# The first two query slabs of an input projection take x times the norm's weights, and the root is multiplied into their output

### Which function is being tuned?

```python
def rmsnorm(x, g):
    y = x * lax.rsqrt(jnp.mean(x * x, axis=-1, keepdims=True) + RMS_EPS)
    return y * g

# in each layer
h = rmsnorm(x, ffn1_norm)
x = x + 0.5 * swiglu(h, wg, wu, wd)          # d_ff = 2816
h = rmsnorm(x, mix_norm)
u = h @ w_in                                 # one combined projection
u_a, u_b, u_c, u_g = split(u)                # RWKV-7, short conv, attention, gates
q, k, v, qi, ki, wi = split(u_c)             # q: 512 columns, k: 256, v: 256, qi: 512, ki: 64, wi: 8
q = rope_partial(rmsnorm(q, q_norm)); ...    # attention, time mixing, convolution
x = x + merged @ w_out
h = rmsnorm(x, ffn2_norm)
x = x + 0.5 * swiglu(h, ...)
x = x + sigmoid(rmsnorm(x, ple_norm) @ ple_gate) * (p @ ple_proj)
```

### What was edited?

TensorE computes the four query tiles (two slabs) from x times the norm's weights, in the form that the feed-forward networks use, and runs the sums of squares after the fourth of the eight chunks of the first slab. VectorE makes the weighted chunks and their rests in the down projection, as each x chunk is done, and multiplies the reciprocal root into the four query tiles between its normalised chunks. ScalarE rounds the weighted chunks there, writes the squares elsewhere, and no longer copies the four query tiles out. All other slabs of the projection take the normalised chunks, as before. The two slab splits of ScalarE that stood between those copies now follow the norm.

```diff
+        fed["mix"] = fed["ffn1"]
...
# TensorE
-                norm()
+                def first_queries():
+                    low, rounded = fed["mix"]
+                    sums = draw()
+                    for s_ in range(2):
+                        s, tiles = slab3(), [draw(), draw()]
+                        for kk_ in range(DC):
+                            if s_ == 0:
+                                eng.wait_ge(*pe.after("h_ready"))
+                            for i in range(2):
+                                dense3(s, DC, 256, i, (rounded, low), "A", start=kk_ == 0, stop=kk_ == DC - 1, out=tiles[i], only=kk_)
+                                if kk_ == DC - 1:
+                                    last().then_inc(*pe.up("bankA_full"))
+                                    pe.mark("gate_full")
+                            if s_ == 0 and kk_ == DC - 5:
+                                for i in range(DC):
+                                    eng.wait_ge(*pe.after("squares"))
+                                    mm(sums[:, 0:T], C("ones"), (ob, oc)[i // 4][:, i % 4, :], start=i == 0, stop=i == DC - 1)
+                                last().then_inc(*pe.up("bankA_full"))
+                                pe.mark("sum_full")
+                        mark_free(1, True)
+
+                first_queries()
...
-                project(6, "h_ready")
+                project(4, "h_ready")
...
# ScalarE
+            def passed_on(n):
+                ac.skip("bankA_full", n)
+                state["A"] += n
+                ac.sent["bankA_free"] += n
...
                 for j in range(4):
                     split(2)
-                    square(2 * j)
-                    square(2 * j + 1)
+                    for i in (2 * j, 2 * j + 1):
+                        if next_name:
+                            feed(i, next_name)
+                        else:
+                            square(i)
                     split(1)
...
-                ffn()
+                ffn("mix")
                 norm()
-                for dst, n in ((q, 4), (k, 2), (v, 2), (qi, 4)):
+                passed_on(5)
+                split(2)
+                eng.wait_ge(*ac.after("q_scaled"))
+                for dst, n in ((k, 2), (v, 2), (qi, 4)):
...
# VectorE
-            def norm(gain, rounded=True):
-                inverse_root(take(), "bankV_free")
+            def norm(gain, queries=None):
+                if queries:
+                    eng.wait_ge(*ve.after("sum_full"))
+                    inverse_root(drawn_bank(), "bankA_free")
+                else:
+                    inverse_root(take(), "bankV_free")
                 for i in range(DC + 2):
+                    if queries and i in (4, DC + 1):
+                        queries(0 if i == 4 else 2)
                     if i < DC:
                         stt(h[:, i, :], x[:, i, :], pc(gain, i), rstd[:, :], ALU.mult, ALU.mult).then_inc(*ve.up("dve_step"))
                         ve.mark("h_chunk")
...
                     for i in (2 * j, 2 * j + 1):
                         stt(x[:, i, :], take()[:, 0:T], 0.5, x[:, i, :], ALU.mult, ALU.add).then_inc(*ve.up("bankV_free"))
                         ve.mark("x_ready")
+                        if next_name:
+                            feed(i, L, next_name)
+                    if next_name:
+                        low(2 * j, next_name)
+                        low(2 * j + 1, next_name)
                     split(1)
...
-                ffn()
+                ffn(L, "mix")
                 eng.wait_ge(*ve.next("params_in", 64))
-                norm("mix")
+
+                def queries(lo):
+                    for i in (lo, lo + 1):
+                        eng.wait_ge(*ve.after("gate_full"))
+                        tt(q[:, i, :], drawn_bank()[:, 0:T], rstd[:, :], ALU.mult).then_inc(*ve.up("bankA_free"))
+
+                norm("mix", queries)
+                ve.mark("q_scaled")
```

More of the change, by code:

```diff
@@ L1305, in norm, with ffn @@
                         embedded(4 + i, 5 + i)
-            def ffn():
+            def passed_on(n):
+                ac.skip("bankA_full", n)
+                state["A"] += n
+                ac.sent["bankA_free"] += n
+            def ffn(next_name=None):
                 root()
-                ac.skip("bankA_full", FC + 1)
-                state["A"] += FC + 1
-                ac.sent["bankA_free"] += FC + 1
+                passed_on(FC + 1)
                 for j in range(FC):
@@ L1760, in norm, with ffn @@
                         ve.mark("h_ready")
-            def ffn():
+            def ffn(L, next_name=None):
                 eng.wait_ge(*ve.after("sum_full"))
@@ L2316, in body @@
                         split(1)
-                ffn()
+                ffn(L)
                 norm("ple")
```

### What does the profiler show before the change?

The page is one execution under the profiler, slowest core; times in us unless marked ns, Lnnn a source line. Parts: engine busy times, 40 slices in busy tenths (PEclk is TensorE's granted clock), DMA queues, the critical chain, the costliest instruction groups (busy, mean ns, idle before and its releaser), DMA issues.

```text
span 2297.8 us, 38025 instructions
## 1 busy us (share of the span) xinstructions
PE 2158.0 (94%) x15048; PEld 1871.5 (81%) x15048; DVE 1370.0 (60%) x2156; ACT 809.4 (35%) x1149; POOL 242.1 (11%) x412
## 2 busy tenths in 40 slices
PE   7999889689999999999999989878899999999998
PEld 7999886235687799999999989843346878999998
DVE  5664468684443556765666644887844435566645
ACT  4333434224120334333543334332332213343333
POOL 1000002553100000000010000035341000000000
PEclk9999999899995999999999999988899959999999
DMA  6445433375500344545445544334563003444452
GB/s 260 177 166 175 142 124 102 109 224 174 177 1 22 112 167 144 184 165 183 150 159 196 174 165 149 123 97 137 170 209 140 20 22 129 165 166 165 166 180 79
DMA packets 118307, 331.30 MB, mean 144 GB/s; under 512 B 18225, under 2 KB 75698, under 8 KB 88050
## 3 DMA queue, kind: packets, MB, share of 16 engines
q1 hardware_dynamic: 97314, 282.11, 35.7%
q0 software_dynamic: 17248, 41.69, 6.0%
q10 hardware_dynamic: 3568, 5.07, 0.6%
HBM read 323.73 MB, written 5.07 MB: 143 GB/s over the span
## 4 chain that ended last, share of the span: by engine, by line
PE 76%; DVE 10%; SPq 7%; ACT 4%; issue 2%; DMA 1%; DVEq 0%; ACTq 0%
PE bank L519 74%; SPq L419 3%; DVE ring_r L1717 2%; SPq L390 2%; ACT arena_r L1274 2%; SPq L401 2%; PE bank L522 1%; DVE tmp L1818 1%; DVE rstd L1748 1%; DVE arena L2123 1%; DVE h L1755 0%; DVE h_r L1722 0%; DMA ring<-in_k 0%; DVE arena L2233 0%; DMA arena<-in_ki 0%
## 5 line engine op out<-in xcount | busy, mean ns | idle before, releaser
L519 PE MATMUL bank<-arena_r 128*128 128x288 f32 (+1 forms) x4016 | 995.6, 297 | 15.0 <-DVE h_r L1722 13.4
L519 PE MATMUL bank<-arena_r,ring_r 128*128 128x288 f32 x2992 | 883.5, 295 | 0.0
L519 PEld LDWEIGHTS bank<-arena_r 128*128 128x128 f32 (+1 forms) x4016 | 700.4, 189 | 22.0 <-DVE h_r L1722 18.1
L1717 DVE TENSOR_TENSOR ring_r<-ring,arena_r 128x2048 fp32r<-128x2048 f32 x216 | 490.0, 2288 | 265.0 <-ACT arena_r L1274 264.3
L519 PEld LDWEIGHTS bank<-arena_r,ring_r 128*128 128x128 f32 x2992 | 564.0, 188 | 0.0
L1274 ACT ACTIVATE arena_r<-ring 128x2048 fp32r<-128x2048 f32 x216 | 411.2, 1909 | 291.1 <-PE bank L519 273.5
L519 PE MATMUL bank<-h_r,arena_r 128*128 128x288 f32 x1360 | 404.5, 297 | 0.0
L519 PE MATMUL bank<-arena 128*128 128x128 f32 (+15 forms) x2344 | 313.5, 331 | 57.9 <-DMA arena<-in_ki 28.7
L519 PEld LDWEIGHTS bank<-arena 128*128 128x128 f32 (+8 forms) x2344 | 227.8, 190 | 129.4 <-issue 50.8
L519 PEld LDWEIGHTS bank<-h_r,arena_r 128*128 128x128 f32 x1360 | 257.9, 190 | 0.8
L519 PE MATMUL bank<-tmp_r,arena_r 128*128 128x288 f32 x832 | 246.2, 296 | 0.0
(11 more groups left out here) (301 smaller groups left out, 2076.9 us busy)
## 6 DMA issues: line engine op xcount, KB each, us to landing
ring<-in_w SPq DMA_DIRECT2D x230, 1024.0 KB, 4.9
ring<-in_v SPq DMA_DIRECT2D x128, 128.0 KB, 3.0
ring<-in_v POOLq DMA_DIRECT2D x128, 128.0 KB, 3.1
ring<-in_k SPq DMA_DIRECT2D x80, 128.0 KB, 3.5
ring<-in_k POOLq DMA_DIRECT2D x80, 128.0 KB, 3.5
arena<-in_k SPq DMA_DIRECT2D x48, 128.0 KB, 3.7
arena<-in_k POOLq DMA_DIRECT2D x48, 128.0 KB, 3.6
arena<-in_ki POOLq DMA_DIRECT2D x128, 32.0 KB, 2.0
```

Source lines behind the costliest of these rows:

```text
L519: state["last"] = nc.tensor.matmul(out, lhsT, rhs, start=start, stop=stop, skip_group_check=True)
L1717: tt(as_r(w_), w_, as_r(slab_r[:, m_ % ROUNDED, :]).bitcast(F32), ALU.subtract).then_inc(*ve.up("dve_step"))
```

### How long did it take before?

| | before |
|---|---|
| time, median of 3 | 2296.87 us (2295.74 to 2300.66) |
| the profiled execution, its own time | 2299.5 us |
| span of the profile | 2297.8 us |
| mean granted TensorE clock | 0.952 of full speed |
| TensorE matmuls busy | 2158.0 us (94%) |
| VectorE busy | 1370.0 us (60%) |
| ScalarE busy | 809.4 us (35%) |
| GpSimd busy | 242.1 us (11%) |
| chain that ended last | TensorE 76%, VectorE 10%, the queue of SyncE 7%, ScalarE 4% |

### What was predicted before the run?

TensorE was taken to bound the kernel almost everywhere except at this norm. 2 x (6.0 + 2.3) = 16.6 us off, less about 1 us for small waits, from 2296.9 us gives 2281 us, between 2277 and 2289.

### What happened to the run time?

The edit saved 0.79% of the run time.

The changed kernel takes 2279.94 us (median of 4, 2278.19 to 2281.69), against 2298.76 us for the kernel before in four runs taken for the comparison; the ratio is 0.9921, with a 95% interval of 0.9905 to 0.9938. In 25 later runs the kernel before had a median of 2296.76 us, with single ones from 2292.7 to 2302.15 us, so the best single figure for the gain is 2296.8 - 2279.9 = 16.8 us; that and the four-run figure of 18.8 us both lie inside the interval. One of the ten executions with one query slab (third experiment) took 2988.96 us at a mean granted clock of 0.644, in a slower state, and is left out of its median.

What follows compares the result with a forecast made beforehand.

Steps and rivals of the forecast that it cites:

- 6.0 us a layer in which TensorE stood idle behind the root: Norm between first feed-forward network and input projection: TensorE's idle wait after the sums, 6.0 us per layer, would be covered.
- 2.3 us in which its next tile ran slowly: First query tile behind the norm: taken 5.5 us after its first matmul, later ones every 3.2 us; 2.3 us per layer.
- the 9.6 us of query work behind the sums: At the norm: query chunks run behind the sums, some 9.6 us, cover the 6.0 us up to the first normalised chunk.
- The chunks ahead of the sums: At the norm: the query tiles' first four chunks, about 3.2 us of matmuls, run ahead of the sums of squares.
- The allowance that wasn't needed: Value slab's split, starting on VectorE behind the last normalised chunk and last two query tiles: less about 1 us for waits.
- The slower outcome that was named: Down projection and behind the norm: late slab splits stop TensorE some 2.3 us at several slabs per layer; 2303 us, slower 0.03.
- VectorE's further work: Per layer, eight weight multiplications, eight subtractions and four query multiplications added, about 9 us; first sixteen mostly in the down projection.
- What passed on: Later stages: most of the saving should pass on, since their chain starts from TensorE's own progress.

Runs made afterwards that it cites:

- third experiment: The changed kernel with one query slab of two tiles made from the weighted chunks, the second from the normalised ones: 2292.45 us (median of 9), ratio 0.9978.

### Why was the prediction right?

The forecast was 2281 us, faster, with a range of 2277 to 2289 us; the kernel took 2279.94 us. The main cause is that TensorE works through the four query tiles while VectorE makes the root and the normalised chunks: with the same work, but the query tiles made to wait for the first normalised chunk, the time was 2297.19 us, that of the kernel before.

**Where the time was.** The forecast put it in the norm between the first feed-forward network and the input projection: 6.0 us a layer in which TensorE stood idle behind the root, and 2.3 us in which its next tile ran slowly, 16.6 us for both layers. That is what was won. The second key tile of layer 1 came at 254.38 us in place of 262.94 us, 8.3 us earlier once 0.25 us from ahead of the norm are taken off, and the stretches of the two layers that hold the norm (from the root ahead of the first network to the end of the projections) became 9.16 and 8.23 us shorter. Measured against 25 runs of the kernel before, the gain is 16.8 us.

**The cause.** It is the overlap: four query tiles of TensorE, 12.8 us of matmuls that need no root, of which 9.6 us run while VectorE and ScalarE make the root and the normalised chunks. With all the work of the change kept, the sums of squares put ahead of the query work, and the query tiles made to start behind the first normalised chunk, the kernel took 2297.19 us, a ratio of 1.0007 (0.9997 to 1.0018) to the kernel before, with a gap of 6.85 us in front of the first query matmul. With the sums in that place and no such wait it took 2282.67 us, so the wait alone is worth 14.5 us. No gain is left for the moved splits, the copies that ScalarE no longer makes, or the chunks prepared earlier.

**How much cover is needed.** The forecast held the 9.6 us of query work behind the sums to be enough for the 6.0 us. It was: TensorE has no wait from 229 to 290 us. With one query slab in place of two, 3.2 us lay behind the sums; TensorE waited 1.86 and 0.86 us, its next tile was paced by VectorE again, and the kernel took 2292.45 us, so that 4.3 of the 16.8 us were left. The second slab is what makes the change work: it has to cover not only the wait for the first normalised chunk but VectorE's whole way through the chunks.

**The chunks ahead of the sums.** The forecast counted on four query chunks ahead of the sums as well. At the norm they don't matter: with the sums in front of all query work, and no wait for the root, the way from the end of the down projection to the second key tile was 23.17 us, against 23.13 us. The whole kernel took 2282.67 us, 2.7 us more, in four executions, and whether that difference is real stays open.

**The slow first tile.** The forecast took its 2.3 us from the times at which ScalarE takes the tiles and gave no cause. Two causes were possible: the granted clock was 0.50 just behind the gap, half of the full 2.4 GHz, and VectorE finished a normalised chunk every 0.8 us. In the kernel before it was VectorE's pace. With the gap of the kernel before filled by 40 matmuls of no use, the clock was full when the tile began. In layer 2 it stayed at 1.00 to the tile's end, and the tile took 5.5 us, against 5.4 us without the filling; in layer 1 the clock fell in the middle of the tile, which then took 6.4 us against 5.5 us. The whole kernel took 2296.84 us, the same as before (1.0005, 0.9996 to 1.0015). The Trainium skill, "TensorE: Matmul & The Clock Gate", section "HAM oscillation — how this bites in real kernels", describes matmuls that begin slowly because a wait ahead of them let the clock fall. The trace agrees on the clock (0.50 behind the 6 us gap), but in the kernel before the paced chunks hid its cost. The cost showed where the query tiles were made to wait and all their chunks were ready behind the gap of 6.85 us: 48 matmuls took 8.0 us in place of 6.3 us. The change takes both away, since TensorE now comes to the normalised chunks late and finds each of them ready when it wants it: from 229 to 260 us the granted clock is 1.00, and a tile takes 3.16 us.

**The allowance that wasn't needed.** About 1 us was taken off for waits at the split of the value slab, which now starts only when VectorE is done with the norm. VectorE's part of that split and of the one behind it ran from 250.29 to 254.7 us, at 2.2 us each, so the value slab was ready at about 252.5 us, and TensorE wanted it at 254.2 us. It did not wait. The slower outcome that was named, late splits stopping TensorE at several slabs, did not occur either: TensorE's waits for the rests of slabs were 2.4 us in four places over the whole execution, before and after. VectorE's further work was 14.7 us, where the forecast had about 9 us a layer, and fell into its idle time. The allowance of 1 us is the term that was off: about 16.6 us were there, and 15.6 us were counted on (15.9 us with the forecast rounded to 2281 us).

**What passed on.** The forecast let nearly all of it pass, as the later stages start from TensorE's own progress. They do: between the projections and the second network's root layer 1 took 548.34 us before and 548.76 us after. In layer 2 the same stage took 549.72 and 546.14 us. With the whole gain undone by the added wait it took 545.3 and 545.8 us in the two layers, and over all six kernels that were run it lay between 545.3 and 549.7 us, so these differences don't follow the change. What they come from was not looked into. They are as large as 3.6 us in one layer, so that the forecast came within about 1 us of the measured median is in part luck.

### What carries over to other kernels?

Where a normalisation stands between two matmul stages, a factor per token can be multiplied into the output: TensorE can begin on the weighted input, and the root is due only when the first tiles are taken out. Give it enough of such tiles to cover the whole way to the last normalised chunk, not just to the first one; with half of them three quarters of the gain were lost, because TensorE arrived while the chunks were still being made one by one. Before charging a slow tile behind a gap to the clock, look at how often its operands arrive: filling the gap raised the clock and bought nothing.

### What did the runs show of the hardware that was not expected?

The granted clock can also fall without an idle gap of several us ahead of it, and does not do so each time. In the kernel before with its idle gap filled by 40 matmuls it was 1.00 up to 242.3 us in layer 1, and then 0.54 for 3.7 us, behind 2.6 us in which ten matmuls ran as VectorE's chunks arrived. In layer 2 of the same execution, with the same filling and chunks at the same pace, it stayed at 1.00 for the whole tile. With one query slab in place of two it was 0.58 for 3.0 us, behind 3.7 us with 1.53 us of matmuls and a wait of 1.86 us. At the lower level the matmuls followed each other every 0.24 us, at the full clock every 0.13 us.

At a granted clock of 1.00 and with 0.3 us of waits in either, the same stretch of work has two lengths. From the second network's root to the next, in layer 2, it takes 204.9 us in the kernel before, but 206.4 us in the changed kernel; ScalarE takes tiles every 3.16 us behind the norm in the changed kernel and every 3.20 us in the kernel before with its gap filled. What sets this was not looked into; it is 1.5 us of 205.
